# Expert rows u and v gathered as one 8 KB row, in rounds of four picks, and a trunk in groups of one and three blocks

### Which function is being tuned?

```python
def reference(x, mem, g_mix, w_in, ...):
    h = x
    a = rmsnorm(h, g_mix);    h = h + hybrid_mixer(a, w_in, ..., w_o, ...)
    a = rmsnorm(h, g_xattn);  h = h + memory_cross_attention(a, rmsnorm(mem, g_mem), w_xq, w_xkv, w_xo)
    a = rmsnorm(h, g_ffn);    h = h + peer_ffn(a, w_pq, sub_keys, u_experts, v_experts)
    return rmsnorm(h, g_final)

def peer_ffn(a, w_pq, sub_keys, u_experts, v_experts):
    q = (t @ w_pq).reshape(T, 8, 2, 128)
    s = einsum('thpd,pkd->thpk', q, sub_keys)             # 128 keys in each half
    top_s, top_i = lax.top_k(s, 16)
    cand = top_s[:, :, 0, :, None] + top_s[:, :, 1, None, :]
    best_s, best_c = lax.top_k(cand.reshape(T, 8, 256), 16)
    expert = i1 * 128 + i2                                # from top_i and best_c
    gate = softmax(best_s)
    act = gelu(einsum('thkd,td->thk', u_experts[expert], t))
    return einsum('thk,thkd->td', gate * act, v_experts[expert])
```

### What does the change do?

The tables u_experts and v_experts are joined side by side on the host into rows of 8 KB, and one gather fetches both halves. A head's picks run in four rounds of four: four dot products, then the gelu, weights and sums of that round between the dot products of the next round. The ring of rows has 8 slots of 8 KB instead of 12 of 4 KB, the weight ring three slots instead of four, and the scratch of the descriptor queue is set to 8192 bytes. The trunk runs on block 0 alone and then on blocks 1, 2 and 3 together; block 0's 8 heads are spread over its choice and the long trunk, block 1's over the choice of the last group, and the heads of blocks 2 and 3 follow. To make room, several tiles of the trunk share space. The core of the diff:

```diff
@@ -28,7 +28,7 @@
 
 SEQ, D = 512, 1024
 NBLK = SEQ // P
-GROUPS = ((0, 1), (2, 3))
+GROUPS = ((0,), (1, 2, 3))
 GMAX = max(len(g) for g in GROUPS)
 DC = D // P
 H, NOPE, ROPE, VD = 8, 64, 32, 64
@@ -40,21 +40,27 @@
 XH, XD = 4, 256
 PH, KEYS, TOPK = 8, 128, 16
 CW = 256
-W_SLOTS = 4
-ROWS = 12
-UNROLL = 3
+W_SLOTS = 3
+MEM_FIRST = 1 if len(GROUPS[0]) == 1 else 2
+ROWS = 8
+UNROLL = 2
+BATCH = 4
+BATCHES = TOPK // BATCH
 BANKS = 5
 SUM_BANK = 6
-HEAD_STEPS = 2 * TOPK + 1
+BATCH_STEPS = 2 * BATCH + 1
+HEAD_STEPS = BATCHES * BATCH_STEPS
 DVE_PICKS = [k for k in range(TOPK) if k % 2 == 0]
 PE_PICKS = [k for k in range(TOPK) if k not in DVE_PICKS]
-DVE_ROWS = TOPK + len(DVE_PICKS)
+DVE_ROWS = len(DVE_PICKS)
 PE_ROWS = len(PE_PICKS)
+DIAGS = PE_ROWS // 2
+DMA_SCRATCH = 8192
 PE_LAG = 5
 EARLY = 8
 FINAL_FROM = NBLK * PH - 2
 LAG = 2
-SCRATCH = 3840
+SCRATCH = 1920
 EPS = 1e-6
 NEG = -1e30
 LOW = -3.0e38
@@ -112,7 +118,7 @@
     for g in range(len(GROUPS)):
         out += [(g, "in", c) for c in range(3)]
         memory = [(g, kind, h) for h in range(XH) for kind in ("xk", "xv")] if g == 0 else []
-        out += memory[:1] + [(g, "uq", 0), (g, "uq", 1), (g, "ukv", 0)] + memory[1:]
+        out += memory[:MEM_FIRST] + [(g, "uq", 0), (g, "uq", 1), (g, "ukv", 0)] + memory[MEM_FIRST:]
         for h in range(RH):
             out += [(g, "qk", h), (g, "vg", h)]
         out += [(g, "o", c) for c in range(4)]
...
@@ -197,12 +204,38 @@
 
         return self.turn * (UNROLL * per_head) + (self.at * per_head + more)
 
-    def slot(self, row):
-        return (self.at * 2 * TOPK + row) % ROWS
-
-    def landed(self, row):
-
-        return self.turn * (16 * UNROLL * 2 * TOPK // ROWS) + 16 * ((self.at * 2 * TOPK + row) // ROWS + 1)
+    def slot(self, k):
+        return (self.at * TOPK + k) % ROWS
+
+    def landed(self, k):
+
+        return self.turn * (16 * UNROLL * TOPK // ROWS) + 16 * ((self.at * TOPK + k) // ROWS + 1)
+
+    def before(self):
+
+        return Head(self.at - 1, self.turn)
+
+    def batch_before(self, q):
+
+        return (self, q - 1) if q else (self.before(), BATCHES - 1)
+
+
+def step_kind(step):
+
+
+
+
+    q, i = divmod(step, BATCH_STEPS)
+    if i == 1:
+        return "weigh", q, None
+    if i == BATCH_STEPS - 1:
+        return "sum", q, BATCH - 1
+    if i == 0:
+        return "dot", q, 0
+    return ("sum", q, i // 2 - 1) if i % 2 == 0 else ("dot", q, i // 2)
+
+
+TAKE_STEP = BATCH_STEPS + 1
 
 def in_loops(eng, first, last, body):
...
@@ -231,7 +264,10 @@
 
-    places = [[(g, i, SHARES[kind]) for i, kind in enumerate(places_of(g))] for g in range(len(GROUPS))]
+    def share(g, kind):
+        return SHARES[kind] * (len(GROUPS[g]) / 2 if kind in ("mp", "add") else 1)
+
+    places = [[(g, i, share(g, kind)) for i, kind in enumerate(places_of(g))] for g in range(len(GROUPS))]
     starts = [places_of(g).index("choose") + 3 for g in range(len(GROUPS))]
     plan = {(g, i): range(0) for of_group in places for g, i, _ in of_group}
     for g, blocks in enumerate(GROUPS):
...
@@ -302,7 +345,7 @@
         g_rows = sb("g_rows", [P, D])
         g_cols = sb("g_cols", [P, len(GAINS), DC])
         w_ring = sb("w_ring", [P, W_SLOTS, DC * CW])
-        rows = sb("rows", [P, ROWS, D])
+        rows = sb("rows", [P, ROWS, 2 * D])
         k_mla = sb("k_mla", [QK, H, SEQ])
         v_mla = sb("v_mla", [P, NBLK, H, VD])
         r_state = sb("r_state", [P, RH, RD])
@@ -311,11 +354,10 @@
         sk = sb("sk", [P, 2, KEYS])
         expert = sb("expert", [P, NBLK * PH, TOPK], U32)
         gate = sb("gate", [P, NBLK * PH, TOPK])
-        mem_rows = rows[:, 2:2 + MT, :]
-        mem_t = rows[:, 2 + MT:4 + MT, :].rearrange("p a (c n) -> p (a c) n", n=MEM)
-        stage_u = sb("stage_u", [P, TOPK], U32)
-        stage_v = sb("stage_v", [P, TOPK], U32)
-        diag = sb("diag", [P, PE_ROWS, P])
+        mem_rows = rows[:, 1, :].rearrange("p (m d) -> p m d", m=MT)
+        mem_t = rows[:, 2, :].rearrange("p (c n) -> p c n", n=MEM)
+        stage = sb("stage", [P, 2, TOPK], U32)
+        diag = sb("diag", [P, DIAGS, P])
         dots = sb("dots", [P, TOPK])
         acts = sb("acts", [P, TOPK])
         pick_w = sb("pick_w", [P, TOPK])
...
@@ -473,17 +517,20 @@
 
             def expert_step(head, step, start=False, stop=False):
 
-                k = step - TOPK - 1
+                kind, q, i = step_kind(step)
+                if kind != "sum":
+                    return
+                head, q = head.batch_before(q)
+                k = q * BATCH + i
                 if k not in PE_PICKS:
                     return
                 nth_pick = PE_PICKS.index(k)
-                s = head.slot(TOPK + k)
+                s = head.slot(k)
                 pe.wait_ge(diag_ready, head.times(PE_ROWS, nth_pick + 1))
-                pe.wait_ge(row_in[s], head.landed(TOPK + k))
                 for i in range(2):
-                    ins = pe.matmul(banks[SUM_BANK + i][:, :], diag[:, nth_pick, :],
-                                    rows[:, s, i * 512:(i + 1) * 512], start=start, stop=stop)
-                ins.then_inc(pe_used, 1)
+                    ins = pe.matmul(banks[SUM_BANK + i][:, :], diag[:, nth_pick % DIAGS, :],
+                                    rows[:, s, D + i * 512:D + (i + 1) * 512], start=start, stop=stop)
+                ins.then_inc(pe_summed, 1)
 
             place = [0]
             later = []
@@ -491,17 +538,22 @@
             def experts(steps):
                 for at_step in steps:
                     n, step = divmod(at_step, HEAD_STEPS)
-                    start = n % PH == 0 and step == TOPK + 1 + PE_PICKS[0]
+                    first_of_block = n % PH == 0
+                    if step_kind(step)[0] != "sum" or (n == 0 and step < BATCH_STEPS):
+                        continue
+                    k = BATCH * step_kind(step)[1] - BATCH + step_kind(step)[2]
+                    start = first_of_block and k == PE_PICKS[0]
                     if start and n:
                         pe.wait_ge(sum_taken.sem, n // PH)
-                    expert_step(Head(n), step, start, n % PH == PH - 1 and step == 2 * TOPK)
+                    stop = first_of_block and k + TOPK == PE_PICKS[-1]
+                    expert_step(Head(n), step, start, stop)
 
             def hook(g):
 
                 later.extend(plan[(g, place[0])])
 
-                ends = any((at_step + 1) % (PH * HEAD_STEPS) == 0 for at_step in later)
+                ends = any(at_step % (PH * HEAD_STEPS) == TAKE_STEP for at_step in later)
                 now = len(later) if ends else max(0, len(later) - PE_LAG)
                 experts(later[:now])
                 del later[:now]
...
@@ -898,17 +949,26 @@
 
             def expert_step(head, step):
 
-                k = step - TOPK - 1
-                if step == TOPK:
-                    act.wait_ge(dve_used, head.times(DVE_ROWS, DVE_ROWS + TOPK))
-                    nc.scalar.activation(acts[:, :], dots[:, :], ACT.Gelu).then_inc(gelu_ready, 1)
-                    act.wait_ge(gelu_ready, head.times(1, 1))
-                    act.wait_ge(weights_ready, head.times(1, 1))
-                elif k in PE_PICKS:
+                kind, q, i = step_kind(step)
+                if kind == "dot":
+                    if i == BATCH - 1:
+                        act.wait_ge(dotted, head.times(TOPK, (q + 1) * BATCH))
+                        nc.scalar.activation(acts[:, q * BATCH:(q + 1) * BATCH], dots[:, q * BATCH:(q + 1) * BATCH],
+                                             ACT.Gelu).then_inc(gelu_ready, 1)
+                        act.wait_ge(gelu_ready, head.times(BATCHES, q + 1))
+                    return
+                head, q = head.batch_before(q)
+                if isinstance(head.turn, int) and head.at < 0:
+                    return
+                if kind == "weigh":
+                    act.wait_ge(weights_ready, head.times(BATCHES, q + 1))
+                    return
+                k = q * BATCH + i
+                if k in PE_PICKS:
                     nth_pick = PE_PICKS.index(k)
 
-                    act.wait_ge(pe_used, head.times(PE_ROWS, nth_pick + 1))
-                    nc.scalar.activation(diag[:, nth_pick, :], ident, ACT.Copy, scale=pick_w[:, k:k + 1])\
+                    act.wait_ge(pe_summed, head.times(PE_ROWS, nth_pick + 1 + PE_ROWS - DIAGS))
+                    nc.scalar.activation(diag[:, nth_pick % DIAGS, :], ident, ACT.Copy, scale=pick_w[:, k:k + 1])\
                         .then_inc(diag_ready, 1)
 
             place = [0]
...
@@ -1212,47 +1276,64 @@
 
             def expert_step(head, b, step):
 
-                if step < TOPK:
-                    s = head.slot(step)
-                    dve.wait_ge(row_in[s], head.landed(step))
-                    nc.vector.tensor_tensor_reduce(out=rows[:, s, :], in0=rows[:, s, :], in1=t_cur[:, :], scale=1.0,
```

(180 more changed lines are left out.)

50 lines of the change are left out of this document (27 added, 23 removed).

### What did one profiled run look like?

The page is one execution under the profiler, slowest core; times in us unless marked ns, Lnnn a source line. Parts: engine busy times, 40 slices in busy tenths (PEclk is TensorE's granted clock), DMA queues, the critical chain, the costliest instruction groups (busy, mean ns, idle before and its releaser), DMA issues. The chain is left out here.

```text
span 2066.4 us, 17787 instructions
## 1 busy us (share of the span) xinstructions
PE 1251.2 (61%) x4342; PEld 810.3 (39%) x4342; DVE 1419.2 (69%) x3044; ACT 372.6 (18%) x916; POOL 1222.3 (59%) x1092
## 2 busy tenths in 40 slices
PE   7899889465566477886767866644433333443333
PEld 6588777342343233664545544422211111111111
DVE  1214322799889977877766677889888985665666
ACT  4421122011123232221112111111110110000101
POOL 0000000576556777766767776777777777777775
PEclk9899999777778688997988978777766666777677
DMA  6233222799878899998999998999999999999997
GB/s 222 82 123 123 102 92 103 293 364 323 281 261 309 319 357 348 355 347 331 401 331 381 355 400 323 352 321 340 329 322 340 339 323 338 387 370 334 336 376 308
DMA packets 165981, 621.92 MB, mean 301 GB/s; under 512 B 23184, under 2 KB 23440, under 8 KB 156944
## 3 DMA queue, kind: packets, MB, share of 16 engines
q0 software_dynamic: 147456, 536.94, 70.7%
q1 hardware_dynamic: 18448, 84.06, 10.9%
HBM read 618.83 MB, written 2.10 MB: 300 GB/s over the span
## 5 line engine op out<-in xcount | busy, mean ns | idle before, releaser
L484 PE MATMUL bank<-rows,diag 128*128 128x512 f32 x1024 | 548.2, 684 | 617.6 <-ACT diag L911 435.7
L1551 POOL DMA_INDIRECT rows<-in_u_experts,stage_u x512 | 605.7, 1183 | 227.4 <-issue 133.8
L1551 POOL DMA_INDIRECT rows<-in_v_experts,stage_v x512 | 589.9, 1152 | 217.5 <-issue 137.8
L1218 DVE CUSTOM_DVE_ANT_0 rows<-rows,t_cur 128x1024 f32<-128x1024 f32 x512 | 607.0, 1225 | 88.4 <-DMA rows<-in_u_experts,stage_u 82.3
L484 PEld LDWEIGHTS bank<-rows,diag 128*128 128x128 f32 x1024 | 211.3, 218 | 919.2 <-issue 383.8
L1235 DVE SCALAR_TENSOR_TENSOR h_sb<-rows,pick_w,h_sb 128x1024 f32<-128x1024 f32 x256 | 329.3, 1286 | 142.0 <-DMA rows<-in_v_experts,stage_v 135.2
L1544 POOL COPY stage_u<-expert 128x16 uint32 (+1 forms) x32 | 13.8, 432 | 383.5 <-DVE expert L1324 383.4
L562 PE MATMUL bank<-a_t,w_ring 128*128 128x256 f32 x768 | 175.6, 389 | 8.9 <-DVE a_t L1184 4.8
L562 PEld LDWEIGHTS bank<-a_t,w_ring 128*128 128x128 f32 x768 | 149.9, 196 | 34.6 <-issue 14.2
L548 PE MATMUL bank<-w_ring,a_t 128*128 128x256 f32 (+1 forms) x704 | 151.5, 377 | 2.8 <-DVE a_t L1184 2.5
L548 PEld LDWEIGHTS bank<-w_ring,a_t 128*128 128x128 f32 x704 | 132.1, 193 | 23.3 <-issue 6.7
(11 more groups left out here) (146 smaller groups left out, 1205.3 us busy)
## 6 DMA issues: line engine op xcount, KB each, us to landing
w_ring<-in_w SPq DMA_DIRECT2D x70, 1024.0 KB, 7.0
rows<-in_u_experts,stage_u POOLq DMA_INDIRECT x512, 6.2
rows<-in_v_experts,stage_v POOLq DMA_INDIRECT x512, 6.2
w_ring<-in_w SPq DMA_DIRECT2D x4, 576.0 KB, 5.5
h_sb<-in_x SPq DMA_DIRECT2D x4, 512.0 KB, 5.9
out<-h_sb SPq DMA_DIRECT2D x4, 512.0 KB, 6.5
w_ring<-in_w SPq DMA_DIRECT2D x2, 640.0 KB, 8.6
rows<-in_mem SPq DMA_DIRECT2D x2, 512.0 KB, 14.4
```

The lines of the kernel that those rows point to most:

```text
L484: ins = pe.matmul(banks[SUM_BANK + i][:, :], diag[:, nth_pick, :], rows[:, s, i * 512:(i + 1) * 512], start=start, stop=stop)
L1218: nc.vector.tensor_tensor_reduce(out=rows[:, s, :], in0=rows[:, s, :], in1=t_cur[:, :], scale=1.0, scalar=0.0, op0=ALU.mult, op1=ALU.add, ...
L1551: nc.gpsimd.indirect_dma_start(rows[:, s, :], None, table[0], bass.IndirectOffsetOnAxis(ap=stage[:, k:k + 1], axis=0)).then_inc(row_in[s], 16)
```

### What were the times without the change?

| What | Value |
| --- | --- |
| time, median of 3 runs | 2090.15 us (2074.19 to 2091.99) |
| the profiled execution, its own time | 2068.68 us |
| its span | 2066.4 us |
| TensorE busy | 1251.2 us (61%) |
| VectorE busy | 1419.2 us (69%) |
| GpSimd busy | 1222.3 us (59%) |
| ScalarE busy | 372.6 us (18%) |
| moved by DMA | 621.92 MB, mean 301 GB/s |
| the gather queue | 536.94 MB, its packets 70.7% of 16 engines' span |

### What was expected?

It took transfers and GpSimd's issue to bound the old last stage, and TensorE the three-block trunk. Terms 255 + 125 + 515 + 475 + 650 + 20 made 2040 us, range 1930 to 2150.

### Faster or slower?

Run time went up by 11.7%.

The changed kernel takes 2328.65 us (median of 4 runs, 2319.03 to 2336.12) against 2084.48 us for the kernel before (the four runs beside it). The ratio is 1.1173, with a 95% interval of 1.1099 to 1.1246: 244 us slower.

What follows compares the result with a forecast made beforehand.

Steps and rivals of the forecast that it cites:

- the rate of the last stage: Last 16 heads, only gathers and sums: old trace's best stretch becomes the rate, 2.54 us per pick, 650 us for 256 picks.
- the tail: End of the kernel, after the last heads' picks: adds 20 us.
- the trunk of three blocks: Blocks 1 to 3 beside under seven heads: 400 us TensorE-bound plus 115 us of sums, 515 us; transfers need only 280.
- The first choice: Start of the kernel: one block of trunk and the memory products need about 255 us, against about 360 before.
- the eight choices of block 0: After block 0's trunk, before the trunk of three blocks: 125 us, an estimate.
- the stage of 24 choices: Eight heads against 24 choices: 420 us as before plus 62 for eight more, about 475 us, above what transfers need.
- the transfers idle beside the long trunk: Three-block trunk: it starves the transfers, taking 515 us where they need only 280.
- What the groups did to the total: Whole kernel: faster gather and earlier start mostly handed back, since the three-block trunk starves the transfers; 2040 us.
- The strongest way to the other side: Long trunk takes 590 us and 8 KB packets move no faster, 2.75 us per pick, 54 us more: 2170 us.

### Why was the prediction wrong?

The prediction was 2040 us, slightly faster than before, in a range of 1930 to 2150; measured were 2328.65 us. Its sum went stage by stage, and each term can be set against the trace after.

**The step that failed first: the rate of the last stage.** The forecast took the best stretch of the old trace, one gather pair every 2.53 us, as the new rate (2.54 us per pick), because the pairing halves GpSimd's work. That gave 670 us with the tail; measured were 822, at 3.13 us per pick. It asked what a transfer can do, and not how soon a slot comes free for the next one. The ring has eight slots. In rounds of four, a slot goes back only when its pick's sum is done, and the sums were interleaved with the next round's dot products, so the round's last sum stood behind the dot product of the pick four places on. The forecast had no term for this wait. The trace shows the loop: landing, dot product, gelu, diagonal, sum on TensorE, slot, issue, landing again, 12.3 us for four picks, 3.1 us per pick. Counted from the code, a turn of this loop moves on by the slots of the ring less the picks of a round. GpSimd waited 443 of 800 us for slots; in the kernel before, in its last stage, 4 of 350.

**This hold on the ring is the main cause of the measured slowdown**, and three edits show it:

| Kernel | Time, us | GB/s in 1500 to 2050 us |
| --- | --- | --- |
| changed kernel | 2328.65 | 332 |
| rounds of two picks instead of four | 2133.93 | 424 |
| that, with six slots instead of eight | 2412.06 | 317 |
| rounds of four, sums moved ahead of the remaining dot products | 2165.83 | 372 |

The shorter hold takes 195 of the 244 us away; taking two slots out of that kernel (its loops are then also unrolled six times instead of twice, which was not separated) brings everything back and more; and moving the sums forward, with the rounds of four kept, takes 163 us away. The count fits the rates: eight slots less four picks and six less two both give four picks a turn, and the turns took 12.3 and 12.7 us. Eight less two give six picks; at 12.3 us a turn that would be 2.05 us per pick, an estimate, which is less than the 2.47 us that the transfers then took, so they set the rate and no longer the ring. So it is not the size of the round by itself that costs, but how long it keeps slots. The capability that the forecast assumed was there: 424 GB/s is 2.47 us per pick, even a little below the 2.54 that was forecast, and from the last choice to the end the kernel with rounds of two took 660 us against 670 forecast.

**The step that failed second: the trunk of three blocks.** The forecast was 515 us, all of it bound by TensorE; the stage took 660 us (340 to 1000). TensorE's busy time in it is 528 us, 122 of it for the sums where 115 were forecast, so its work was sized well. What failed is that it would run nearly without gaps: here it was 0.80 busy. The 0.96 that the forecast names for the undisturbed first trunk is one stretch of 100 us; over the whole 360 us it was 0.87 (311.4 us). A part of the gaps is the ring again, because VectorE works in program order and stood 138 us between 360 and 960 us before rows that had not landed; with rounds of two it stood there for 1.1 us. From block 0's last choice to block 1's first passed 655 us, and with rounds of two 605, still 90 more than forecast. TensorE's waits in that remainder are many and short, the largest sum 25 us, for the diagonals of ScalarE; what lies behind them was not separated.

Together the two steps are the whole miss. Cut at the choices, the last stage came out 154 us above the forecast and the long trunk 140, and the other stages 12 us below in sum.

**What held.** The first choice was forecast at 255 us and stands at 249.5 (in the kernel before it stood at 375.2, and not at about 360); the eight choices of block 0 took 96 us instead of 125; the stage of 24 choices took 498 instead of 475 (the forecast's own terms, 420 and 62, make 482). That the transfers idle beside the long trunk was right in the trace: by the DMA share 271 us of that stage.

**What the groups did to the total** was not what the forecast, and the first theory after the result, made of it. If the idle transfers beside the long trunk were the cause, groups of two and two would have won most of the 244 us back. They made the changed kernel 57 us slower, 2385.35 us. With groups of two and two, 16 heads have to pass beside the choices and the second trunk, and at the rate of the held ring the time from the first choice to the second group's first one was 1112 us instead of the 887 of the kernel before. With groups of one and three only eight heads are there, and the first gather comes 126 us earlier. So, as these times suggest, the new groups hid part of the ring's cost. Where the ring holds less, with rounds of two, the sign turns: 2112.08 us with two and two, 2133.93 with one and three.

**The strongest way to the other side that the forecast named** had a longer trunk (590 us) and 8 KB packets at 2.75 us per pick, 2170 us in all. Both came out on that side (660 us and 3.13 us per pick), but the reason it gave for the rate was the packet, and that is refuted by the 424 GB/s. Nor did GpSimd wait for space for its descriptors: with groups of two and two, doubling the queue's scratch to 16384 bytes changed nothing (2391.29 us in one run, against 2385.35).

**What stays open.** With rounds of two the paired kernel is still 2.6% slower than the kernel before, and with the old groups too 1.5% (interval 0.9 to 2.1%). With both, from the first choice to the second group's first one it needs 969 us where the kernel before needs 887; the choices of the second group take 425 where they took 417, and what follows them 342 where it was 387. So the pairing wins in the last stage and loses where gathers run beside the first choices and the trunk. Three weight slots instead of four are hardly the reason: TensorE waited for weights 3.3 us in the whole changed kernel. Eight slots of whole picks beside 12 of single rows, the tiles of the trunk that now share space, and ScalarE, which now has a gelu for each round and loads its function tables 142 times instead of 65 (182 us instead of 83), are left as candidates; none was tried.

### What carries over to other kernels?

Before a ring is re-cut into larger slots, count for one slot everything from the landing to the release in program order, and not only the bytes: the bytes that can be in flight, over the time of that loop, cap the rate. When two things share a slot, the slot lives as long as the longer-lived one, here v, which waited for a whole round of u. And place the steps that free slots as early as their data allow; that edit alone gave 163 us here, with no change in the work.

### What did the runs show of the hardware?

More gathers under way give more bandwidth well past two. Time from issue to landing over time per pick in the last stage (the median of the whole kernel over the rate of 1500 to 2050 us) gives as an estimate 2.2 gathers of 1 MB in flight at 317 GB/s, 2.5 at 332, 2.8 at 372 and 3.3 at 424.

The two lines of the page, of the changed kernel and of the one with rounds of two (median us from issue to landing last):

```profile
rows<-in_uv,stage POOLq DMA_INDIRECT x512, 7.8
```

```profile
rows<-in_uv,stage POOLq DMA_INDIRECT x512, 8.2
```

The Trainium skill, "DMA: Bandwidth & Descriptors", section "Where 436 GB/s comes from", puts the ceiling of the fabric at 435 GB/s and says that for transfers from HBM the HBM side, about 358, binds. Its section "Measured" calls about 358 what each of two cores gets when both stream, and has for a core alone 341 GB/s for a transfer of 1 MB and 425 for one of 16 MB. With this core alone, rows of 8 KB picked by index were gathered from HBM at 424 GB/s for 550 us: the 358 did not bind here, and the rate is close to the 435 and to the 425. Here 424 was reached with transfers of 1 MB, several of them in flight.

The DMA busy share misleads as a measure of room. In the changed kernel it was 0.87 at 332 GB/s and suggested 382 at most; with more in flight it was 1.01 at 424.

TensorE was slower at the same sums. The 1024 matmuls with 512 columns (min/median/max ns) before and after:

```profile
L484 PE MATMUL bank<-rows,diag x1024: 590/593/1224, 414.1 to 2056.8; 128*128 128x512 f32 x171
```

```profile
L531 PE MATMUL bank<-rows,diag x1024: 590/964/1222, 288.3 to 2312.8; 128*128 128x512 f32 x171
```

The two ends, 590 and 1222 ns, are the clock's two levels, 2.4 and 1.2 GHz. Before, a head's eight sums ran close together and the median is at the fast level; after, the sums come two in a round with waits of up to 7.7 us before them in the last stage, and their total busy time rose from 548.2 to 728.3 us. The Trainium skill, "TensorE: Matmul & The Clock Gate", section "HAM oscillation — how this bites in real kernels", describes a TensorE that is throttled again in every wait for data; the rows agree, with waits for ScalarE's diagonals in the place of data. The slow sums lie in the loop that gives slots back (3.80 us for one pick's sum in one turn of the loop), so they lengthen the hold; how much of the 244 us that is was not measured by itself. They are not what the shorter rounds mended: with rounds of two the sums took 724.8 us, almost as long, in a kernel 195 us faster.
